# One half step of V rows ahead of four mixer products of a hybrid decoder layer

**Profile.** How to read it: one execution, slowest core, us unless ns; L and a number is a source line. 1 busy time by engine, 2 the same in 40 slices (tenths; PEclk the granted TensorE clock), 3 DMA queues, 4 the chain that set the end, 5 groups by cost and what they waited for, 6 DMA issues and landing times.

```text
span 1939.0 us, 16786 instructions
## 1 busy us (share of the span) xinstructions
PE 1556.1 (80%) x4829; PEld 766.5 (40%) x4829; DVE 1308.3 (67%) x3093; ACT 436.4 (23%) x1034; POOL 1235.5 (64%) x1370
## 2 busy tenths in 40 slices
PE   7998969888998887796488787877877786777776
PEld 5796655445554443252133232332323232222222
DVE  7840358898887977758898777566777536444445
ACT  2343112254423220301121112111212112111111
POOL 0073026776667665667777777777777767777772
PEclk9998979989999898897799988989899998999999
DMA  6363458998999998989999999999999999999996
GB/s 228 115 163 95 130 205 325 392 334 331 347 375 403 354 375 329 367 288 343 394 409 408 409 410 409 409 410 409 409 409 409 409 409 409 409 409 409 409 410 258
DMA packets 186699, 675.08 MB, mean 348 GB/s; under 512 B 20976, under 2 KB 23456, under 8 KB 186192
## 3 DMA queue, kind: packets, MB, share of 16 engines
q0 software_dynamic: 167056, 609.25, 81.3%
q1 hardware_dynamic: 17632, 59.51, 8.7%
q10 hardware_dynamic: 1920, 5.24, 0.7%
HBM read 669.71 MB, written 3.69 MB: 347 GB/s over the span
## 4 chain that ended last, share of the span: by engine, by line
DMA 25%; PE 24%; DVE 21%; POOL 18%; issue 9%; ACT 2%; ACTq 0%; POOLq 0%; SPq 0%; DVEq 0%
DMA wring<-in_pu,region 8%; PE bank L1022 8%; DMA region<-in_pu,region 8%; POOL region L677 4%; POOL region L690 4%; DMA region<-in_pv,region 4%; POOL wring L677 4%; DVE region L1484 4%; PE bank L917 4%; DVE wring L1484 3%; DMA small<-in_pv,region 3%; PE first_banks L917 2%; POOL xT L690 2%; PE bank L731 1%; DMA xT<-in_pv,region 1%
## 5 line engine op out<-in xcount | busy, mean ns | idle before, releaser
L1022 PE MATMUL bank<-region,small 128*128 128x512 f32 (+1 forms) x724 | 366.2, 648 | 98.2 <-ACT small L1775 58.5
L690 POOL DMA_INDIRECT region<-in_pv,region x320 | 330.9, 1034 | 159.2 <-issue 77.7
L677 POOL DMA_INDIRECT region<-in_pu,region x298 | 314.2, 1054 | 157.8 <-issue 80.7
L1484 DVE CUSTOM_DVE_ANT_0 wring<-wring,first_banks 128x1024 f32<-128x1024 f32 x228 | 275.7, 1220 | 203.8 <-DMA wring<-in_pu,region 202.6
L677 POOL DMA_INDIRECT wring<-in_pu,region x278 | 273.6, 984 | 108.4 <-issue 70.4
L1484 DVE CUSTOM_DVE_ANT_0 region<-region,first_banks 128x1024 f32<-128x1024 f32 x156 | 189.2, 1220 | 128.5 <-DMA region<-in_pu,region 127.6
L1022 PEld LDWEIGHTS bank<-region,small 128*128 128x128 f32 (+1 forms) x724 | 136.2, 198 | 312.5 <-issue 223.4
L1022 PE MATMUL bank<-region 128*128 128x512 f32 x364 | 175.5, 618 | 40.7 <-DMA region<-in_pv,region 24.9
L1484 DVE CUSTOM_DVE_ANT_0 region<-region 128x1024 f32<-128x1024 f32 x142 | 171.4, 1225 | 39.4 <-DMA region<-in_pu,region 38.2
L1783 ACT ACTIVATE region<-region 128x4 f32<-128x4 f32 x144 | 29.6, 205 | 724.5 <-DVE region L1484 724.2
L1775 ACT ACTIVATE small<-small,region 128x128 f32<-128x128 f32 (+1 forms) x315 | 101.9, 385 | 241.6 <-DVE region L1453 213.3
(11 more groups left out here) (362 smaller groups left out, 2390.6 us busy)
## 6 DMA issues: line engine op xcount, KB each, us to landing
wring<-in_w SPq DMA_DIRECT2D x100, 512.0 KB, 7.0
region<-in_pv,region POOLq DMA_INDIRECT x320, 11.4
region<-in_pu,region POOLq DMA_INDIRECT x298, 9.8
wring<-in_pu,region POOLq DMA_INDIRECT x278, 15.4
region<-in_w SPq DMA_DIRECT2D x4, 512.0 KB, 6.5
small<-in_small ACTq DMA_DIRECT2D x1, 1669.0 KB, 8.9
xT<-in_xT SPq DMA_DIRECT2D x1, 1536.0 KB, 12.7
region<-in_x SPq DMA_DIRECT2D x3, 512.0 KB, 14.6
```

Of the source, the lines that this page charges most:

```text
L677: pool.indirect_dma_start(ring_u[u_at.place[q]], None, io["pu"], bass.IndirectOffsetOnAxis(ind[:, k:k + 1], 0)).then_inc(g_u[u_at.place[q] ...
L690: pool.indirect_dma_start(ring_v[v_at.place[q]], None, io["pv"], bass.IndirectOffsetOnAxis(ind[:, k:k + 1], 0)).then_inc(g_v[v_at.place[q] ...
L1022: last = mm(bank[6 + hf][0:tn, :], diagonal[diag_at[d]][:, 0:tn], ring_v[v_at.place[q]][:, 512 * hf:512 * hf + 512], start=k == 0, stop=t ...
L1484: V.tensor_tensor_reduce(out=ring_u[u_at.place[q]], in0=ring_u[u_at.place[q]], in1=first_banks[:, :] if t > 1 else x1[t], scale=1.0, scala ...
```

**Old kernel.**

- median of 3 runs: 1936.31 us
- profiled execution, its own time: 1940.79 us
- its span in the trace: 1939.0 us
- TensorE busy: 1556.1 us (80%)
- VectorE busy: 1308.3 us (67%)
- GpSimd busy: 1235.5 us (64%)
- ScalarE busy: 436.4 us (23%)
- moved by DMA: 675.08 MB, mean 348 GB/s
- mean granted TensorE clock: 0.928

**Reference program.**

```python
def token_mixer(x, pos, h0_re, h0_im, k_buf, v_buf, p):
    z = x @ p['w_in'] + p['b_in']
    u, q, k, v, g_ssm, g_attn = jnp.split(z, SPLITS, axis=-1)
    y, h_re, h_im = s5_scan(u, ...)
    ga, gb = jnp.split(gelu(y) @ p['w_glu'] + p['b_glu'], 2, axis=-1)
    ssm_branch = ga * jax.nn.sigmoid(gb)
    o, k_win, v_win = window_attention(partial_rope(q), partial_rope(k), v, sinks)
    attn_branch = o @ p['w_attn_up']
    merged = jax.nn.sigmoid(g_ssm) * ssm_branch + jax.nn.sigmoid(g_attn) * attn_branch
    return merged @ p['w_out'], ...

def peer(x, p):                       # 8 heads, top 16 of 128 x 128 keys for each
    q = (x @ p['peer_wq']).reshape(n, 8, 2, 64)
    ...                               # idx, gate: (n, 8, 16)
    h = einsum('nhkd,nd->nhk', peer_u[idx], x)
    a = gelu(h) * gate
    return einsum('nhk,nhkd->nd', a, peer_v[idx])

def decoder_layer(x, ...):            # ALPHA = 2 ** 0.25
    x1 = layer_norm(ALPHA * x + token_mixer(x, ...), ln1)
    return layer_norm(ALPHA * x1 + peer(x1), ln2)
```

**Patch.** Five `wait` items are added to the mix: one ahead of the `turn` items (transposes of q and k), one ahead of the `wo` items (output products of tiles 2 and 3), one ahead of the first `wo_last` of tile 4, which before stood in one entry with the `drain_wo` items, and two more ahead of the `xt` item of tile 4 (transposes of its normed tile).

```diff
-    attention = [[("qkv", 2)], [("qkv", 3)], [("qkv", 4)], [("turn", 2), ("turn", 3), ("turn", 4)], [("s", *parts[0])], [("p", *parts[0]), ("s", *parts[1])]]
+    attention = [[("qkv", 2)], [("qkv", 3)], [("qkv", 4)], [("wait",)], [("turn", 2), ("turn", 3), ("turn", 4)], [("s", *parts[0])], [("p", *parts[0]), ("s", *parts[1])]]
...
-    mix += [[("wo", k)] for k in range(8)]
-    mix += [[("drain_wo", 2, 0), ("drain_wo", 2, 1), ("wo_last", 4, 0)], [("ln", 2)], [("wo_last", 4, 1)]]
+    mix += [[("wait",)]] + [[("wo", k)] for k in range(8)]
+    mix += [[("drain_wo", 2, 0), ("drain_wo", 2, 1)], [("wait",)], [("wo_last", 4, 0)], [("ln", 2)], [("wo_last", 4, 1)]]
     mix += [[("drain_wo", 3, 0), ("drain_wo", 3, 1)], [("ln", 3)], [("drain_wo", 4, 0), ("drain_wo", 4, 1), ("xt", 2)], [("ln", 4)], [("xt", 3)]]
-    mix += [[("wait",)], [("xt", 4)], [("wait",)]] + [[("wq", 1, h)] for h in range(8)]
+    mix += [[("wait",)], [("wait",)], [("wait",)], [("xt", 4)], [("wait",)]] + [[("wq", 1, h)] for h in range(8)]
```

**Forecast.** Row transfers were taken as the bound, TensorE stalls reaching them through V buffers. Of at most about 23 us (19.0 stall, about 4 slower work) a third was counted: 1936.3 - 7 = 1929 us, range 1913 to 1945 us.

**Outcome.** Change in run time: +0.36%.

The changed kernel takes 1945.27 us, median of 24 runs, against 1937.71 us of the kernel before, median of 24 runs beside them: ratio 1.0036, 95% interval 1.0026 to 1.0046. That is slower by 7.6 us, where about 7 us less were forecast, and 0.27 us outside the range. The profiled execution took 1942.48 us by its own time (span 1940.5 us), only 1.7 us more than the one of before: the profiles tell where time went, the medians how much.

A forecast was written before the change was run, and what follows sets the result against it.

The forecast's parts named there:

- the gain that was forecast: Over the whole kernel, a third of at most about 23 us of TensorE time would be saved, about 7 us.
- The fourth gains nothing: At the turn item the 7.18 us stall lies inside, waiting for a ScalarE copy, so nothing is saved there.
- 19.0 us of stall at three products: TensorE stalls ahead of output products (6.06), last tile's output product (6.48) and its transposes (6.50 us) could go.
- some 4 us of slower work behind them: Twelve products take 6.77 us after a stall, 5.42 us without: some 1.3 us each, about 4 us to save.
- only changes its name: V rows put ahead need diagonals from VectorE, which TensorE already awaits, so part of each gap stays; no separate size.
- The way to the slower side: Denser mix before output products holds V buffers longer; no stall saved, 9 us lost, 1945 us; over 0.5% slower: 0.20.
- V rows shifted to TensorE: The planner moves some V rows from VectorE, lengthening how long V buffers are held; part of the 9 us loss.
- The denser mix: Ahead of the output products, where TensorE runs without pause, it holds V buffers longer; part of the 9 us loss.

**Why the prediction was wrong.**

The main cause: the change lengthened a stall of TensorE that the prediction had looked at and set aside. Inside the turn item (the transposes of q and k of tiles 2 to 4) TensorE waits for a ScalarE copy that takes 0.6 us. That wait grew from 7.18 to 13.62 us. The copy now stands behind a gelu, the gelu behind two dot products, and between TensorE's first transposes and these dot products VectorE now has most of two top-k items of some 4.9 us each, where it had one. Three changes of the slow kernel, each against the kernel before in its own comparison, take nearly all of its 7.6 us away: with the turn item a half step (two slots, each a U row and a V row for every token) earlier again it is 1.0 us slower, with that placeholder (one of the added `wait` items) put elsewhere 1.4 us, and with only the ScalarE copy issued earlier 1.1 us, its stall 5.7 us. None of the three is measurably slower than the kernel before. None is faster either: the stall accounts for the slowdown, and the gain that was forecast is missing besides.

Point by point:

- "The fourth gains nothing": the stall at the turn item is inside it and waits for a ScalarE copy, so a placeholder ahead of the item cannot shorten it. Seen rightly, and the step that failed: from "gains nothing" the sum took "costs nothing". A placeholder ahead of an item moves the item against the other engines' work, and a wait inside it moves too. It cost about 6.5 us: so much came back when only the ScalarE copy was issued earlier. Without this one placeholder the kernel takes 1933.95 us beside 1938.96 us of before, ratio 0.9967: 12.6 us better than the changed kernel against its own comparison, so about half of that goes by way of this stall.
- The gain: 19.0 us of stall at three products and some 4 us of slower work behind them, of which a third, about 7 us, was counted. This step failed too, in every kernel with all five placeholders. With only the ScalarE copy issued earlier the long turn stall is out of the way, and TensorE stands still for 7.3 us less from 660 to 960 us than before; yet the kernel takes 1938.70 us beside 1937.65 us, ratio 1.0005 (0.9987 to 1.0023). In the changed kernel 7.25 + 2.80 + 0 = 10.05 us of the three stalls remain, and the work behind the shorter one is no faster: twelve products take 7.08 us (6.77 before). With the four other placeholders alone 5.0 us were gained and all three stalls were gone. That is near the size that was forecast, but TensorE stood still only 6.7 us less there, hardly a difference to the kernel that gained nothing, so no run shows that the 5.0 us came from these stalls.
- The placeholder ahead of the output products made no room: the last merge and the first output product lie one half step apart, as before. Its 4.0 us of cost are less than the 6.2 us that the schedule places in a half step of two slots (568.3 us over 184 slots), so it depends on the rounding whether it moves anything. Where the placeholder of the turn item was missing, they lay two half steps apart and the stall was gone.
- Part of each gap "only changes its name". Right: where 6.50 us were waited for VectorE ahead of the last transposes, 3.68 us are now waited for a diagonal. With the turn placeholder left out, a 7.08 us wait for VectorE moved ahead of the closing product of tile 1's sum, and the wait ahead of tile 3's transposes grew from 5.19 to 7.29 us.
- The way to the slower side was named by two causes that the runs rule out, and that its 1945 us was nearly met is luck: no row or working stands behind its 9 us. V rows shifted to TensorE: with the kernel before's set of rows put into the changed order, it stays at 1945.19 us. The denser mix: with five placeholders and the turn item not held, the ratio is 1.0001. Yet density has a share: the turn placeholder alone on the kernel before gives 0.9992, with a stall of 10.0 us, and there the top-k item of head 6 stays a half step further on. And V buffers (the places of gathered V rows) are held longer, as was said, but not in the slow kernel alone: from 300 to 540 us GpSimd waits 28.7 us for V buffers that TensorE frees, against 17.9 us before, but 24.9 to 28.6 us also in the five variants that are not slower.
- Still open: from 300 to 540 us transfers fell from 345 to 322 GB/s, and in the five variants that cure or avoid the slowdown they are still at 325 to 331. Most of that loss is common to them, the stretch behind 540 us gives it back in each, and no run tells its cause. Also open is how the turn stall reaches the end of the kernel: from 300 to 940 us the trace of the changed kernel moves 351 GB/s, as much as before, and those of the variants 352 to 354. And open is which of three differences (one placeholder less, the room ahead of the output products, 66 rows on VectorE instead of 64) makes the kernel without the turn placeholder faster than the one where it stands elsewhere.

"Each engine has its own instruction stream", and they meet only at semaphores, says the Trainium skill, "Trainium Architecture — The Big Picture", section "Inside one NeuronCore". The trace agrees: ScalarE is busy for 23% of the changed kernel's span, and yet TensorE waited 13.62 us for one 0.58 us copy that stood behind a gelu in ScalarE's stream.

**What to carry to other kernels.**

A placeholder in a schedule from which several engines take their order of work is no local edit: it moves one item against everything that the other engines do, so follow each wait inside the moved item to the instruction that releases it, and look at what will stand ahead of that one on its own engine afterwards. Look too whether the placeholder opens a gap at all: one smaller than the unit in which work is placed may leave the order as it was. When several such edits are made at once, time them one by one, and each also taken out of the whole, since here the same edit cost nothing alone and 12.6 us among the others. And a stall that is gone is not yet time gained: see whether the engine stands still for less time over the whole stretch, and time the kernel even then, since here some 7 us less of standing still went with 5.0 us gained in one kernel and with nothing in another.

**What was not expected.**

The length of the stall and the time did not go by one factor. In the changed kernel the stall was shortened by 4.5, 6.4 and 7.9 us in three ways, and the time by 6.6, 6.2 and 6.5 us: the same each time within the noise, although transfers behind it have room to catch up (382 to 394 GB/s from 540 to 700 us, against 409 in the saturated stretch). In the kernel before, the same stall grew by 2.8 us and the time did not move. So the step in time lies between stalls of about 10 and 13.6 us, as far as these kernels tell; why it lies there is not shown.
